# Part of the depthwise convolution's taps moved to ScalarE products and accumulating GpSimd-queue transfers

## The edit

VectorE loses 30 of its 162 taps and TensorE loses 6 of its 24. These 36 taps are products that ScalarE writes (`activation` with a scale for each partition). The first product of a chunk is the start of a third accumulator, `added(c)`, which is the next chunk's `cv` (for the last chunk the `sg` buffer). Each further product goes into one of two halves of `hb`, and a DMA of the GpSimd queue, 128x1024 float32 from SBUF to SBUF, adds it to `added(c)`. GpSimd waits before each such transfer of a chunk after the first until all earlier ones have landed, and ScalarE waits before it overwrites a half until the transfer from it has landed. VectorE adds `added(c)` to `cv` at the end of a chunk. ScalarE's products stand in its program between the weight conversion, the diagonals and the sigmoids of the next chunk. The memory queries move from `hb` to `pt0`. The places of the other VectorE work within a chunk are now given as shares of its taps.

```diff
-PE_TAPS = [0, 4, 4, 4, 6, 6]
-HM0_AT, ATT_AT = (2, 24), (4, 27)
+PE_TAPS = [0, 4, 4, 2, 4, 4]
+ADD_TAPS = [5, 7, 7, 7, 7, 3]
+ADD_BEFORE = [sum(n - 1 for n in ADD_TAPS[:c]) for c in range(len(ADD_TAPS))]
+PROD_BEFORE = [sum(ADD_TAPS[:c]) for c in range(len(ADD_TAPS))]
+V_TAPS = [list(range(p + n, CW)) for p, n in zip(PE_TAPS, ADD_TAPS)]
+
+def _tap(c, share):
+    return c, V_TAPS[c][int(share * len(V_TAPS[c]))]
+
+HM0_AT, ATT_AT = _tap(2, 0.78), _tap(4, 0.84)
...
+        def added(c):
+            return E["cv"][:, c + 1, :] if c + 1 < CT else C["sg"][:].rearrange("p a n -> p (a n)")
+
+        def product(i):
+            return hb[:, i % 2 * T:(i % 2 + 1) * T]
+
+        def wait_added(eng, n):
+            for k in range(2):
+                if n + 1 - k >= 2:
+                    eng.wait_ge(sem(f"tap_added{k}"), 16 * ((n + 1 - k) // 2))
...
+            for c in range(CT):
+                for k in range(ADD_TAPS[c] - 1):
+                    i = ADD_BEFORE[c] + k
+                    pool.wait_ge(sem("tap_ready"), PROD_BEFORE[c] + k + 2)
+                    if k >= 1:
+                        wait_added(pool, i)
+                    pool.dma_start(added(c), product(i), accum_op=ALU.add).then_inc(sem(f"tap_added{i % 2}"), 16)
...
+            def tap(c, k):
+                if c < 0 or k >= ADD_TAPS[c]:
+                    return
+                j = PE_TAPS[c] + k
+                i = ADD_BEFORE[c] + k - 1
+                if k == 0:
+                    act.wait_ge(sem("cin_ready"), 2 * c + 2)
+                    to = added(c)
+                else:
+                    wait_added(act, i - 1)
+                    to = product(i)
+                act.activation(to, E["cin"][:, c % 2, j:j + T], ACT.Copy, scale=cw[:, c, j:j + 1]).then_inc(sem("tap_ready"), 1)
+
             for c in range(CT):
+                tap(c - 1, 0)
+                tap(c - 1, 1)
                 if c == GLU_FIRST:
                     advance(CH["qm", 0, 0])
                     for t in range(TT):
-                        tile_copy(("qm", 0, 0, t), hb[:, t * WC:(t + 1) * WC])
+                        tile_copy(("qm", 0, 0, t), C["pt0"][:].rearrange("p a n -> p (a n)")[:, t * WC:(t + 1) * WC])
+                        if t in (1, 3, 5, 7):
+                            tap(c - 1, 2 + t // 2)
                 advance(CH["glu", 0, c])
...
+                if c != GLU_FIRST:
+                    tap(c - 1, 2)
+                    tap(c - 1, 3)
                 for h in range(2):
...
                     act.activation(C["sg"][:, s % 2, :], bank(3 + 2 * (s % 2)), ACT.Sigmoid).then_inc(sem("sig_ready"), 1)
...
+                    if h == 0 and c != GLU_FIRST:
+                        tap(c - 1, 4)
+                        tap(c - 1, 5)
+                for k in range(6, ADD_TAPS[c - 1] if c else 0):
+                    tap(c - 1, k)
+            for k in range(ADD_TAPS[CT - 1]):
+                tap(CT - 1, k)
...
-                for k, j in enumerate(range(PE_TAPS[c], CW)):
+                for k, j in enumerate(V_TAPS[c]):
...
-                dve.tensor_tensor(cv[:, c, :], cv[:, c, :], odd, ALU.add).then_inc(sem("conv_ready"), 1)
+                link(dve.tensor_tensor(cv[:, c, :], cv[:, c, :], odd, ALU.add))
+                wait_added(dve, ADD_BEFORE[c] + ADD_TAPS[c] - 1)
+                dve.tensor_tensor(cv[:, c, :], cv[:, c, :], added(c), ALU.add).then_inc(sem("conv_ready"), 1)
```

More of the change, by code:

```diff
@@ L355, in raw_heads @@
                 return E["kT"][:, 2:4, :].rearrange("p a n -> p (a n)")
+            if name == "hm0":
+                return C["pt0"][:].rearrange("p a n -> p (a n)")
             return C["hb2"][:] if name == "hq0" else hb[:]
+        def added(c):
[6 more added lines that the diff above has]
+                    eng.wait_ge(sem(f"tap_added{k}"), 16 * ((n + 1 - k) // 2))
         def chunk_done(eng, n):
@@ L1312, in glu @@
                                   C["sg"][:, s % 2, :], ALU.mult).then_inc(sem("cin_ready"), 1)
-            glu_at = {0: (9, 18), 1: (8, 15), 2: (15, 21)}
+            shares = {0: (0.3, 0.6), 1: (0.25, 0.5), 2: (0.55, 0.8), 3: (0.4, 0.7), 4: (0.35, 0.65)}
+            glu_at = {_tap(c, share): (c + 1, h) for c in shares for h, share in enumerate(shares[c])}
             odd = gb[:]
@@ L1322, in tap_linked @@
                 dve.wait_ge(v_step, step[0] - 1)
-            weights_at = {(0, 3): ("glu", 0, 1), (1, 6): ("glu", 0, 2), (1, 20): ("qm", 0, 0), (2, 19): ("glu", 0, 3),
-                          (3, 7): ("glu", 0, 4), (4, 7): ("glu", 0, 5)}
+            weights_at = {_tap(0, 0.1): ("glu", 0, 1), _tap(1, 0.1): ("glu", 0, 2), _tap(1, 0.6): ("qm", 0, 0),
+                          _tap(2, 0.6): ("glu", 0, 3), _tap(3, 0.15): ("glu", 0, 4), _tap(4, 0.1): ("glu", 0, 5)}
             advance(CH["glu", 0, 0])
@@ L1330, in _ @@
                 dve.wait_ge(sem("cin_ready"), 2 * c + 2)
-                for k, j in enumerate(range(PE_TAPS[c], CW)):
+                for k, j in enumerate(V_TAPS[c]):
                     src, tap = cin[:, c % 2, j:j + T], cw[:, c, j:j + 1]
-                    if k == 0 and j == 0:
+                    if k == 0 and not PE_TAPS[c]:
                         tap_linked(dve.tensor_scalar(cv[:, c, :], src, tap, None, ALU.mult))
@@ L1346, in _ @@
                                                             op1=ALU.add))
-                    if c + 1 < CT and j in glu_at.get(c, (12, 20)):
-                        glu(c + 1, glu_at.get(c, (12, 20)).index(j))
+                    if (c, j) in glu_at:
+                        glu(*glu_at[c, j])
                     if (c, j) in weights_at:
```

## The program it belongs to

```python
def conformer_conv(u, conv_w, ln_g, ln_b):
    a, gate = jnp.split(u, 2, axis=-1)
    c = a * jax.nn.sigmoid(gate)
    c = lax.conv_general_dilated(
        c, conv_w.astype(c.dtype)[:, None, :], window_strides=(1,),
        padding=[(CONV_WIDTH - 1, 0)], dimension_numbers=("NWC", "WIO", "NWC"),
        feature_group_count=CONV_CH)
    c = layer_norm(c, ln_g, ln_b)
    return jax.nn.silu(c)
```

## The kernel as it stood

| | |
|---|---|
| time, median of 3 runs | 1447.14 us (1447.08 to 1449.7) |
| the profiled execution's own time | 1444.05 us |
| its span | 1442.3 us |
| TensorE busy | 1218.1 us (84%) |
| VectorE busy | 913.2 us (63%) |
| ScalarE busy | 588.1 us (41%) |
| GpSimd busy | 207.7 us (14%) |
| DMA of the GpSimd queue | 17856 packets, 33.59 MB |

### Its profile

One profiled execution on the slowest core, in us unless ns is written; L12 is line 12 of the kernel. 1 busy time (PEld: TensorE's weight loads), 2 busy tenths in 40 slices (PEclk: granted clock), 3 DMA queues, 4 the chain that ended last, 5 costly groups with the idle time before them and its releaser, 6 DMA issues.

```text
span 1442.3 us, 20522 instructions
## 1 busy us (share of the span) xinstructions
PE 1218.1 (84%) x7881; PEld 1025.5 (71%) x7881; DVE 913.2 (63%) x1590; ACT 588.1 (41%) x1076; POOL 207.7 (14%) x145
## 2 busy tenths in 40 slices
PE   3798998698789966999938999978998993999990
PEld 2776786355389955888827999956788983888870
DVE  3649979989452355777758431443875446577765
ACT  4531112024541233666637323245663232566650
POOL 1000000000000003666510000000000001465430
PEclk9889999799889977999978999998999996999995
DMA  8311201000050135999958110000005132799968
GB/s 294 89 32 30 59 1 55 4 1 1 15 205 30 61 118 211 385 380 376 342 197 284 45 60 23 23 1 1 1 1 187 48 114 94 290 381 380 388 222 349
DMA packets 90617, 208.24 MB, mean 144 GB/s; under 512 B 24693, under 2 KB 56439, under 8 KB 80536
## 3 DMA queue, kind: packets, MB, share of 16 engines
q1 hardware_dynamic: 57312, 158.35, 30.1%
q0 software_dynamic: 17856, 33.59, 6.3%
q10 hardware_dynamic: 15352, 14.98, 3.0%
HBM read 189.04 MB, written 49.28 MB: 165 GB/s over the span
## 4 chain that ended last, share of the span: by engine, by line
PE 74%; DVE 11%; issue 6%; DMA 4%; ACT 4%; ACTq 0%; SPq 0%; DVEq 0%; POOLq 0%
PE PS L1469 8%; PE PS L1470 8%; PE PS L1471 8%; PE PS L1638 7%; PE PS L1626 4%; PE PS L1627 4%; PE PS L1628 4%; PE PS L1607 4%; PE PS L1699 3%; PE PS L1721 3%; PE PS L1722 3%; PE PS L1723 3%; PE PS L1807 2%; PE PS L1446 2%; DVE cv L1345 1%
## 5 line engine op out<-in xcount | busy, mean ns | idle before, releaser
L1469 PE MATMUL PS<-whi,hth_a 128*128 128x256 f32 x768 | 219.8, 286 | 15.9 <-DVE htl_a L1376 12.6
L523 POOL DMA_INDIRECT xg<-hn,idx x62 | 64.5, 1041 | 1132.1 <-DVE idx L1166 1017.0
L1471 PE MATMUL PS<-whi,htl_a 128*128 128x256 f32 x768 | 218.0, 284 | 0.0
L1470 PE MATMUL PS<-wlo,hth_a 128*128 128x256 f32 x768 | 217.6, 283 | 0.0
L962 DVE TENSOR_TENSOR wlo<-wraw,whi 128x2048 fp32r<-128x2048 f32 (+1 forms) x81 | 182.5, 2257 | 12.9 <-ACT whi L574 12.8
L574 ACT ACTIVATE whi<-wraw 128x2048 fp32r<-128x2048 f32 (+1 forms) x81 | 152.2, 1883 | 83.7 <-PE PS L1471 55.7
L1469 PEld LDWEIGHTS PS<-whi,hth_a 128*128 128x128 f32 x768 | 146.6, 191 | 17.1 <-DVE htl_a L1376 13.5
L1626 PE MATMUL PS<-whi,xth 128*128 128x256 f32 x496 | 147.1, 297 | 2.9 <-ACT xth L614 2.9
L530 POOL DMA_INDIRECT ybuf<-ysb,idx x62 | 137.8, 2223 | 65.9 <-DVE ysb L1193 27.4
L1470 PEld LDWEIGHTS PS<-wlo,hth_a 128*128 128x128 f32 x768 | 146.1, 190 | 0.2 <-issue 0.2
L1471 PEld LDWEIGHTS PS<-whi,htl_a 128*128 128x128 f32 x768 | 145.4, 189 | 0.0
(11 more groups left out here) (259 smaller groups left out, 2511.4 us busy)
## 6 DMA issues: line engine op xcount, KB each, us to landing
wraw<-in_moe_w_in SPq DMA_DIRECT2D x62, 1024.0 KB, 9.2
dn<-in_moe_w_down SPq DMA_DIRECT2D x32, 512.0 KB, 9.9
hb<-in_moe_w_down SPq DMA_DIRECT2D x30, 512.0 KB, 10.2
X<-in_x SPq DMA_DIRECT2D x16, 512.0 KB, 10.4
hn<-hb ACTq DMA_DIRECT2D x16, 512.0 KB, 3.1
yg<-ybuf SPq DMA_DIRECT2D x8, 1024.0 KB, 11.8
wraw<-in_w_in_a SPq DMA_DIRECT2D x12, 512.0 KB, 4.7
V<-ybuf SPq DMA_DIRECT2D x5, 1024.0 KB, 8.0
```

Of the source, the lines that this page charges most:

```text
L1469: pe.matmul(o, hi(k)[:, tok], whi(n)[:, ws], start=k == 0, stop=False)
L1470: pe.matmul(o, hi(k)[:, tok], wlo(n)[:, ws], start=False, stop=False)
L1471: ins = pe.matmul(o, lo(k)[:, tok], whi(n)[:, ws], start=False, stop=k == nk - 1)
```

## A guess before measuring

VectorE was taken to bound the convolution: 36 us of taps less about 7 us of closing sums gives 29 us, less 6 to 10 us of waits leaves about 21 us, so 1426 us, range 1412 to 1456.

## On the chip

New time over old: 0.9941, so faster.

The changed kernel takes 1439.38 us (median of 7 runs, 1435.99 to 1442.47) where the kernel before takes 1448.13 us in the same comparison (median of 7). The ratio is 0.9941, with a 95% interval of 0.9926 to 0.9956: 8.75 us faster. 1426 us was forecast; 1439.38 us lies inside the stated range of 1412 to 1456 us, but the gain is 42% of the 21 us forecast.

A forecast was written before the change was run, and what follows sets the result against it.

The forecast's parts named there:

- 21 us forecast: Whole kernel: of 29 us less VectorE work, 6 to 10 us go to waits and about 21 us remain as gain.
- slow transfers: Accumulating adds of 9 us or more: thirty in series need 270 us, kernel about 1470 us; chance of slower 0.22.
- VectorE loses 29 us of work: Convolution, 107 to 365 us: 30 taps at 1.20 us go, six closing sums add about 7 us, leaving 212 us.
- TensorE loses about 11 us: Same stretch: six taps at 1.78 us leave TensorE, 11 us, and it keeps 217 us of work.
- An accumulating transfer takes 5 to 7 us: GpSimd's adds, with issue and semaphore: six need 30 to 42 us, about fitting a chunk of about 38 us.
- ScalarE has room: Same stretch: ScalarE, busy 53 us before, gets 36 products, an estimated 40 us, and can take them.
- I take 6 to 10 us of the 29 as lost: VectorE and TensorE then need nearly the same time, so their waits on each other may grow, costing 6 to 10 us.
- VectorE bounds the stretch: From 107 to 365 us VectorE is busy 241 of 258 us, TensorE 228; what the stretch loses the kernel loses.

## Afterwards

### Why the prediction was right in direction and wrong in size

The main cause of the measured outcome: the change frees 29.3 us of VectorE's time in the convolution, but 21.4 us of that turned into waits, because two pieces of work stand at the wrong place in the engines' in-order programs. On VectorE the head norm of the memory queries stands ahead of the second gating of the fourth chunk, which TensorE waits for. On ScalarE the last chunk's three products stand ahead of the copies of the transposed memory queries, which TensorE also waits for. TensorE had stood 15.65 us ahead of the fifth chunk's diagonal products before; that fell to 1.53 us, but the two places brought stands of 8.91 and 7.51 us, so its idle time from the second gating of the convolution to the first subtraction of the mean was 32.5 us, where it had been 31.5 us before. With the same work, and only these two places changed, the kernel took 1422.89 us in place of 1439.38 us. So their order cost 16.5 us, more than the 12 us by which the gain fell short; what is left, 25.0 us against the kernel before, is the 21 us forecast and a little more.

That 1439.38 us lies inside the stated range bears out no step of it: the one way to a smaller gain that was spelled out, slow transfers, did not come up.

- **VectorE loses 29 us of work (36 us of taps, 7 us of closing sums back).** Right: its busy time to the end of the last closing sum fell from 240.5 to 211.2 us.
- **TensorE loses about 11 us.** Right in count, 8.8 us in size: its diagonal products took 46.1 us before and 37.3 us after. The fourth chunk's two taps ran at half clock after (6.12 us; 3.67 us in a run where they had full clock), and the last chunk's partly.
- **An accumulating transfer takes 5 to 7 us, six for a chunk fit.** Right: 4.5 us from issue to landing, about 5.1 us from one to the next where they follow each other. With each cut to 16 of 1024 columns the kernel took 1440.55 us, no less than the change. The way to the other side, 9 us or more for a transfer, did not come up, and VectorE waited for no transfer in the change; with both places mended it waited 4.6 us for them at two closing sums. The Trainium skill, "DMA: Bandwidth & Descriptors", section "Rules for kernel authors", says that an accumulating DMA reads its destination and writes it later with nothing held in between, so the next one into the same bytes has to wait for its semaphore; the kernel is written by it, and in the trace transfers into the same target are issued at least 5.0 us apart, each after the one ahead has landed. Only the first of a chunk, which has another target, follows closer (1.4, 1.8 and 2.1 us behind the last one of the chunk before). The same page, section "Anatomy of one DMA — SWDGE (gpsimd) path", has about 2.0 us of fixed cost for a transfer; the 8 KB ones landed in 2.0 us. Its fit for plain loads would give 3.2 us for 512 KB as an estimate; these, which also read their target, took 4.5 us, and the measurement stands.
- **ScalarE has room.** Right in total, 90 us of work in 249 us, and yet the failure in part: what matters of ScalarE is not its load but what stands ahead of the copy that TensorE waits for. With the copies put ahead of the last three products TensorE's stand there fell from 7.51 to 1.43 us, and the kernel took 1430.02 us.
- **"I take 6 to 10 us of the 29 as lost" to waits.** This is the step that failed. 21.4 us were lost. The forecast put this loss down to two engines with nearly the same work and didn't set the order of the programs before and after side by side. Taps 16 and 15 of 20 (shares 0.8 and 0.78) put a head norm of 10 us ahead of a gating that TensorE needed, and TensorE stood 8.9 us. With the two gatings of that chunk moved alone the kernel took 1433.29 us. With both places mended VectorE's idle time is 5 us above that of the kernel before (21.9 against 16.7 us), a little below the 6 to 10 us that the forecast allowed.
- **VectorE bounds the stretch.** Right only in part. Before, TensorE stood 15.65 us because VectorE came late to a gating, a stand that the forecast didn't name, and the change removed it. But what VectorE's relief is worth depends on where its work stands. In the change as it is, with TensorE's taps put back and VectorE's work 37 us below that of before, the kernel took 1446.95 us, the same as before (ratio 1.000, 0.9989 to 1.0012). With the same taps and both places mended it took 1427.55 us. A busy share of 94% names the engine that has the work, which need not be the one whose relief is paid out. How much an earlier place for the late gating would have given in the kernel before, with no tap moved, no run shows.

### What to carry to other kernels

When work is taken off an in-order engine, everything else in its program moves forward in time: list each item that waits for another engine or that another engine waits for, and compare the order of those items before and after, not only the shares. Places given as fractions of a loop that gets shorter can swap; here 0.78 and 0.8 of 20 taps did. A producer's small copies that the critical engine waits for go ahead of any bulk work put on the same engine, and a stand of TensorE is to be priced with what follows it at half clock, as the stands of 7.5 and 8.9 us were here.

### What the runs showed of the hardware

- A wait of TensorE can cost more than its length. After standing 7.5 us it did eight transposes in 1.97 us in place of 1.03 and four score products in 3.78 us in place of 1.98, at a granted clock of 0.50 (1.2 GHz) where it had 1.00 (2.4 GHz) before the stand; after standing 8.9 us two taps took 6.12 us, against 3.67 us after 1.96 us. The length of the last wait alone doesn't decide it: after waits of 1.43 and 0.78 us the four score products took 1.99 us with only the copies put first, and 3.41 us, part of it at the low clock, with both places changed. The Trainium skill, "TensorE: Matmul & The Clock Gate", section "What's actually happening", says that the slow level is the default and that activity lifts it; the traces agree.
- An SBUF to SBUF transfer of 128x1024 float32 that adds to its target, from GpSimd's queue, landed in 4.5 us (median of 28), and in 2.0 us with 128x16. VectorE's taps kept their 1.28 us beside them (mean 1.28 us before and after), though the DMA engines' share rose from 0.09 to 0.52 in the stretch.
